# The first layer of the key and value compressor as a two-tap filter of three products, with GpSimd making the differences

## What was changed

The blocks are taken in pairs. With e = s(2m), o = s(2m+1) and e' = s(2m+2), block 2m is (A+B) o + A (e - o), and block 2m+1 is (A+B) o + B (e' - o). So a half is now 24 matmuls with 2x64 columns (2x33 for the prompt) in place of 16 with 2x127 (2x65). GpSimd makes A+B once, and for each of the groups of a half (2 or 4) the two differences, 128x248 or 128x256 elements each, one after the other. VectorE joins the three products in three operations for each half and writes `hid`, where ScalarE now applies the gelu in place. The larger operands take the place of `qB`, which is stored to DRAM ahead of the stores of the new rows, and loaded again after half 16. Some semaphores are replaced by the chains of their engines.

```diff
--- before
+++ after
...
+        q_spill = nc.dram_tensor("q_spill", [P, NH * T], F32, kind="Internal").ap()
...
             sp_units(sp, phases["ab_n"], [wcols(w, N_COLS[j // 2] + P * (j % 2), P) for j in range(10)])
 
+            sp.wait_ge(a_ps, 16)
+            sp.dma_start(q_spill, qB[:, :, :].rearrange("p h t -> p (h t)")).then_inc(q_mv, 16)
...
-        xp = at("xp", R_X + H, [P, 4, SEQ])
+        xp = [at("xp0", R_G + 3 * H, [P, 3, 8, 2, 64]), at("xp1", R_X + H, [P, 3, 8, 2, 64])]
+        wab = [at("wab0", R_G + 3 * H + 12288, [P, 8, P]), at("wab1", R_X + H + 12288, [P, 8, P])]
         w1c = at("w1c", R_X + A + H, [P, 2, 16, P])
...
-        hid = at("hid", R_H + 29536, [P, 2, 2 * NCMP_S])
+        hid = at("hid", R_H + 29536, [P, 2, 2, 128])
         w2c = at("w2c", R_H + 31584, [P, 2, 64])
         pe_rows = at("pe_rows", R_H + 32096, [32, P])
+        p2s = at("p2s", R_H + 32096, [P, 2, 64])
...
+        MADE_ONCE = 4
+
+        def made(x):
+            return MADE_ONCE + 2 * (half_groups(x)[-1][0] + 1)
+
+        def pairs_of(x):
+            return 33 if x < 2 else 64
+
+        def differences(eng, x):
+            c, k = divmod(x, 2)
+            even, odd, diff = xp[k][:, 0, :, :, :], xp[k][:, 1, :, :, :], xp[k][:, 2, :, :, :]
+            for gi, h, g in half_groups(x):
+                eng.wait_ge(m_xp, gi + 1)
+                lo, hi = (0, 31) if h == 0 else (31, 63)
+                eng.tensor_tensor(diff[:, :, g, lo:hi], even[:, :, g, lo + 1:hi + 1], odd[:, :, g, lo:hi], ALU.subtract)                    .then_inc(m_df, 1)
+                eng.wait_ge(m_df, MADE_ONCE + 2 * gi + 1)
+                m = slice(32 * h, 32 * h + (33 if c == 0 else 32))
+                eng.tensor_tensor(even[:, :, g, m], even[:, :, g, m], odd[:, :, g, m], ALU.subtract).then_inc(m_df, 1)
...
             pool.wait_ge(unit_done, AB_END)
+            pool.wait_ge(q_mv, 16)
+            for k in range(2):
+                pool.memset(xp[k][:, 2, :, :, :], 0.0).then_inc(m_df, 1)
+            pool.wait_ge(m_w, 48)
+            for k in range(2):
+                pool.tensor_tensor(wab[k][:, :, :], w1c[:, k, 0:8, :], w1c[:, k, 8:16, :], ALU.add).then_inc(m_df, 1)
+            pool.wait_ge(m_pv, 4)
+            pool.wait_ge(m_df, MADE_ONCE)
+            for x in range(5):
+                differences(pool, x)
             pool.wait_ge(g_sst, 16)
             pool.wait_ge(g_so, 1)
             hv = hatt[:, :, 0:SEQ].rearrange("p h (c t) -> p c h t", t=P)
             pool.memset(hv[:, :, :, 0:64], 0.0).then_inc(g_z, 1)
-            for c in range(NT + 1):
-                low(c)
+            differences(pool, 5)
+            differences(pool, 6)
+            for c in range(NT):
+                differences(pool, 7 + c)
+                if c >= 1:
+                    low(c - 1)
+            differences(pool, 15)
+            low(NT - 1)
+            low(NT)
+            differences(pool, 16)
+            differences(pool, 17)
...
+            def joined(x):
+                c, k = divmod(x, 2)
+                n = pairs_of(x)
+                dve.wait_ge(m_h, x + 1)
+                if c >= 1:
+                    dve.wait_ge(m_o, c)
+                both = psum[:, 2 + k, 256:384].rearrange("p (g m) -> p g m", g=2)[:, :, 0:n]
+                s, v = link("dve", dve.tensor_copy(p2s[:, :, 0:n], both))
+                dve.wait_ge(s, v)
+                for z in range(2):
+                    own_ = psum[:, 2 + k, 128 * z:128 * z + 128].rearrange("p (g m) -> p g m", g=2)[:, :, 0:n]
+                    dst = hid[:, k, :, :].rearrange("p g (m z) -> p z g m", z=2)[:, z, :, 0:min(n, 64)]
+                    ins = dve.tensor_tensor(dst, own_, p2s[:, :, 0:n], ALU.add)
+                    if z == 0:
+                        link("dve", ins)
+                ins.then_inc(m_hp, 1)
...
                 update(l, 0)
+                if l >= 3:
+                    joined(l - 3)
...
+            joined(4)
             outputs(1)
...
                 normed(c)
+                joined(6 + c)
             gated(NT - 1)
+            joined(14)
             outputs(6)
             permute(NB, 0)
             permute(NB, 1)
+            joined(15)
             dve_keys(dve)
+            joined(16)
             outputs(7)
             dve_keys_low(dve)
+            joined(17)
             outputs(8)
...
-                    act.activation(xp[:, 2 * k + g, :].rearrange("p (e n) -> p e n", e=8)[:, :, 64 * half:64 * half + 64],
-                                   psum[:, gi % 2, :].rearrange("p (n e) -> p e n", e=8), ACT.Copy)\
+                    act.activation(xp[k][:, 0:2, :, g, 32 * half:32 * half + 32],
+                                   psum[:, gi % 2, :].rearrange("p (m z e) -> p z e m", z=2, e=8), ACT.Copy)\
                         .then_inc(m_xp, 1)
...
-                act.wait_ge(m_h, x + 1)
+                act.wait_ge(m_hp, x + 1)
                 if c == 0:
-                    act.activation(hbias[:, k:k + 1], psum[:, 2 + k, 64:65], ACT.Copy).then_inc(m_be, 1)
-                    act.wait_ge(m_be, k + 1)
-                    src = psum[:, 2 + k, 0:130].rearrange("p (g n) -> p g n", g=2)[:, :, 0:n]
-                else:
-                    act.wait_ge(m_o, c)
-                    src = psum[:, 2 + k, 0:2 * n].rearrange("p (g n) -> p g n", g=2)
-                act.activation(hid[:, k, 0:2 * n].rearrange("p (g n) -> p g n", g=2), src, ACT.Gelu_apprx_tanh,
+                    s, v = link("act", act.activation(hbias[:, k:k + 1], hid[:, k, 0, 64:65], ACT.Copy))
+                    act.wait_ge(s, v)
+                act.activation(hid[:, k, :, 0:n], hid[:, k, :, 0:n], ACT.Gelu_apprx_tanh,
                                bias=hbias[:, k:k + 1]).then_inc(m_hg, 1)
...
+            act.wait_ge(q_mv, 16)
             pairs(0)
...
-                n = NCMP_P + 2 if c == 0 else NCMP_S
+                n = pairs_of(x)
                 follow = half_groups(x + 1) if x + 1 < HALVES else []
                 pe.wait_ge(m_xp, half_groups(x)[-1][0] + 1)
-                if c >= 1:
-                    pe.wait_ge(m_hg, x - 1)
-                xv = xp[:, 2 * k:2 * k + 2, :].rearrange("p g (e n) -> p g e n", e=8)
-                o = psum[:, 2 + k, 0:2 * n].rearrange("p (g n) -> p g n", g=2)
+                if c == 0:
+                    pe.wait_ge(m_df, made(x))
+                else:
+                    pe.wait_ge(m_hp, x - 1)
+                terms = ((256, wab[k], 0, 1), (0, w1c[:, k, :, :], 0, 0), (128, w1c[:, k, :, :], 8, 2))
                 for q in range(4):
-                    for j in range(4 * q, 4 * q + 4):
-                        s = j // 8
-                        last = pe.matmul(o, w1c[:, k, j, :], xv[:, :, j % 8, s:s + n], start=(j == 0), stop=(j == 15))
+                    for i in range(6 * q, 6 * q + 6):
+                        c0, weights, first, operand = terms[i // 8]
+                        j = i % 8
+                        if i == 8:
+                            pe.wait_ge(m_df, made(x))
+                        o = psum[:, 2 + k, c0:c0 + 128].rearrange("p (g m) -> p g m", g=2)[:, :, 0:n]
+                        last = pe.matmul(o, weights[:, first + j, :], xp[k][:, operand, j, :, 0:n],
+                                         start=(j == 0), stop=(j == 7))
                     if q == 3:
                         last.then_inc(m_h, 1)
...
+            q_back = q_spill.rearrange("p (h t) -> p h t", h=NH)
+            sp.wait_ge(q_mv, 16)
+            sp.wait_ge(m_h, 17)
+            sp.dma_start(qB[:, :, 0:2 * P], q_back[:, :, 0:2 * P]).then_inc(q_mv, 16)
+            sp.dma_start(qB[:, :, 2 * P:T], q_back[:, :, 2 * P:T]).then_inc(m_kn, 16)
...
             pe.wait_ge(m_cm, 2)
+            pe.wait_ge(q_mv, 32)
...
+            act.wait_ge(q_mv, 32)
             act_queries(act, 0)
```

More of the change, by code:

```diff
@@ L811, in build @@
         a_wg = sem("gate_weights_landed")
-        a_wgh = sem("gate_weights_high")
         a_wgs = sem("gate_weights_split")
@@ L817, in build @@
         s_lb0 = sem("lower_bound_shifted")
-        s_lbr = sem("lower_bound_ready")
         s_lm = sem("level_masks")
@@ L915, in dve_gate_weights @@
             dve.wait_ge(a_wg, 16)
-            dve.memset(fold[:, :], 0.0).then_inc(a_wgh, 1)
+            link("dve", dve.memset(fold[:, :], 0.0))
             dve.tensor_copy(wgs[:, :, 24:32], zeroc[:, 0:1].unsqueeze(2).to_broadcast([P, KT, 8])).then_inc(a_wgs, 1)
-            dve.tensor_copy(wgs[:, :, 0:24], wg_raw[:, :, :]).then_inc(a_wgh, 1)
-            dve.wait_ge(a_wgh, 2)
+            s, v = link("dve", dve.tensor_copy(wgs[:, :, 0:24], wg_raw[:, :, :]))
+            dve.wait_ge(s, v)
             dve.tensor_copy(fold[0:24, :], ident[0:24, 0:24]).then_inc(a_wgs, 1)
@@ L932, in dve_bounds @@
             dve.wait_ge(s, v)
-            dve.tensor_scalar(lbound[:, 1, :], lbound[:, 0, :], -1.0, 1.0, ALU.mult, ALU.add).then_inc(s_lbr, 1)
```

(22 more changed lines are left out.)

## The computation

```python
segs = kv[:, :nseg * CMP_STRIDE].reshape(B, nseg, CMP_STRIDE, 2, N_KV_B, HD_B)
blocks = jnp.concatenate([segs[:, j:j + n_cmp] for j in range(r)], axis=2)      # r = 2
blocks = blocks + pe.transpose(1, 0, 2)[:, :, None, :]
flat = blocks.transpose(0, 1, 3, 4, 2, 5).reshape(B, n_cmp, 2, N_KV_B, CMP_BLOCK * HD_B)
hid = jax.nn.gelu(jnp.einsum('bnkgf,kfh->bnkgh', flat, w1))
return jnp.einsum('bnkgh,khd->bnkgd', hid, w2)
```

## The kernel as it stood

| quantity | value |
|---|---|
| median of 3 runs | 2916.55 us (2914.92 to 2917.1) |
| the profiled execution, its own time | 2917.17 us |
| span of its profile | 2915.4 us |
| TensorE busy | 2804.9 us, 96% of the span |
| GpSimd busy | 1008.8 us, 35% |
| hidden product (L1484) busy | 132.0 us |
| 383 to 445 us: TensorE, VectorE, ScalarE, GpSimd busy | 60.46, 46.18, 28.17, 0.00 us of 62 |
| 490 to 600 us: the same | 109.05, 34.68, 54.87, 9.94 us of 110 |
| a store of 4128 KB from SBUF to DRAM, issue to landing | 12.9 us |

### One profiled run, no edit

The page is one execution under the profiler, slowest core; times in us unless marked ns, Lnnn a source line. Parts: engine busy times, 40 slices in busy tenths (PEclk is TensorE's granted clock), DMA queues, the critical chain, the costliest instruction groups (busy, mean ns, idle before and its releaser), DMA issues.

```text
span 2915.4 us, 49271 instructions
## 1 busy us (share of the span) xinstructions
PE 2804.9 (96%) x21195; PEld 2672.6 (92%) x21195; DVE 1190.1 (41%) x1244; ACT 625.0 (21%) x1092; POOL 1008.8 (35%) x484
## 2 busy tenths in 40 slices
PE   7999989999898799999999999999999999999998
PEld 7999878876776599999999999999999999999998
DVE  5121273345543215444334444416335434444345
ACT  4100044546665302000110001211111110001102
POOL 6342100100002444444344444533554434444340
PEclk9999999989999899999999999999999999999999
DMA  5111243200103531111111111311211111111111
GB/s 182 45 45 49 87 138 94 90 31 2 74 2 131 174 109 44 51 44 44 50 43 50 43 45 48 123 38 50 93 39 52 44 51 43 47 46 43 50 50 58
DMA packets 204235, 185.46 MB, mean 64 GB/s; under 512 B 8013, under 2 KB 185426, under 8 KB 202362
## 3 DMA queue, kind: packets, MB, share of 16 engines
q1 hardware_dynamic: 193290, 160.28, 17.6%
q0 software_dynamic: 4608, 16.78, 1.5%
q10 hardware_dynamic: 6192, 6.29, 0.8%
HBM read 162.41 MB, written 25.09 MB: 64 GB/s over the span
## 4 chain that ended last, share of the span: by engine, by line
PE 79%; issue 8%; DVE 6%; ACT 2%; POOL 2%; DMA 2%; SPq 0%; POOLq 0%; DVEq 0%; ACTq 0%
PE psum L266 49%; PE psum L476 6%; PE psum L298 5%; PE psum L1484 4%; PE psum L1890 2%; PE psum L286 2%; DVE xlo L338 2%; PE psum L1864 2%; POOL whl L237 1%; PE psum L1827 1%; PE psum L1468 1%; DMA wrow<-in_state_win_kv 1%; POOL whl L240 1%; DVE nmax L1993 1%; PE psum L313 1%
## 5 line engine op out<-in xcount | busy, mean ns | idle before, releaser
L266 PE MATMUL psum<-xhi,whl 128*128 128x344 f32 x4656 | 864.0, 320 | 1.3 <-ACT vCs L692 0.6
L237 POOL TENSOR_TENSOR whl<-wraw,zeroc 128x1024 fp32r<-128x1024 f32 x186 | 372.9, 2005 | 1172.2 <-PE psum L266 815.1
L266 PEld LDWEIGHTS psum<-xhi,whl 128*128 128x128 f32 x4656 | 756.2, 188 | 2.3 <-issue 2.1
L240 POOL TENSOR_TENSOR whl<-wraw,whl 128x1024 fp32r<-128x1024 f32 x186 | 501.6, 2697 | 14.6
L266 PE MATMUL psum<-xlo,whl 128*128 128x344 f32 x2328 | 494.1, 321 | 0.0
L266 PE MATMUL psum<-ahi,whl 128*128 128x344 f32 x2304 | 427.5, 320 | 0.2
L266 PEld LDWEIGHTS psum<-xlo,whl 128*128 128x128 f32 x2328 | 394.1, 189 | 0.0
L266 PEld LDWEIGHTS psum<-ahi,whl 128*128 128x128 f32 x2304 | 373.2, 188 | 4.4 <-DVE ftmp L558 3.7
L545 DVE CAST ahi<-frel 128x1032 fp32r<-128x1032 f32 x64 | 170.7, 2667 | 476.3 <-ACT frel L522 475.8
L520 ACT ACTIVATE frel<-psum 128x1032 f32<-128x1032 f32 x64 | 66.1, 1033 | 1231.9 <-PE psum L266 1190.0
L558 DVE TENSOR_TENSOR ftmp<-psum,fscale 128x1032 f32<-128x1032 f32 x127 | 156.3, 1231 | 307.7 <-PE psum L266 247.3
(11 more groups left out here) (430 smaller groups left out, 3062.7 us busy)
## 6 DMA issues: line engine op xcount, KB each, us to landing
wraw<-in_w_ffn SPq DMA_DIRECT2D x128, 512.0 KB, 3.8
rows<-in_cache_cmp_kv SPq DMA_DIRECT2D x128, 128.0 KB, 2.5
wraw<-in_w_in_ab SPq DMA_DIRECT2D x26, 512.0 KB, 3.7
hT<-h_spill SPq DMA_DIRECT2D x8, 1032.0 KB, 8.1
wraw<-in_w_in_c SPq DMA_DIRECT2D x16, 512.0 KB, 3.9
h_spill<-hT SPq DMA_DIRECT2D x4, 1032.0 KB, 8.3
h_spill<-hT SPq DMA_DIRECT2D x1, 4128.0 KB, 12.9
wrow<-in_state_win_kv SPq DMA_DIRECT2D x4, 1024.0 KB
```

Source lines behind the costliest of these rows:

```text
L237: pool.tensor_tensor(whl[:, s, 0, :], raw, zeroc[:, 0:1].to_broadcast([P, UNIT]), ALU.add).then_inc(w_hi, 1)
L240: pool.tensor_tensor(whl[:, s, 1, :], raw, whl[:, s, 0, :].bitcast(F32), ALU.subtract).then_inc(w_ready, 1)
L266: last = pe.matmul(psum[:, 3 * bset + c, 0:TC], w, rhs[ah][:, k0 + k, c * TC:(c + 1) * TC], start=(k == 0 and n == 0), stop=(k == kn - 1 a ...
```

## Measured

The edit hardly moved the run time (+0.37%).

The kernel takes 2928.19 us (median of 4, 2920.23 to 2932.74) against 2915.74 us of the kernel before (2910.74 to 2917.1): a ratio of 1.0037, 95% interval 1.0025 to 1.0049. It is slower by 12 us where 13 us faster was forecast.

What follows compares the result with a forecast made beforehand. TensorE was taken to set the end where the change acts: 18 us from the last 12 halves, less 2, plus 4 between the levels, less 0.8, less 6, made 13 us faster, 2903 us, between 2892 and 2917.

Steps and rivals of the forecast that it cites:

- A half of a sample falls from 6.88 to 5.34 us of TensorE: Hidden product: 24 new matmuls are 48 records, 5.34 us, so each of 16 sample halves gives back 1.5 us of TensorE.
- the last 12 of the 14 halves: Last 12 halves: 18 us gained, less 2 us for halves 14 to 17, where GpSimd just keeps up.
- Each half of the prompt falls by perhaps 0.6 us: Hidden product of the prompt: its two halves give back perhaps 0.6 us of TensorE each.
- GpSimd keeps up, a difference takes about 0.72 us: Halves: eight differences with waits take 6.5 to 7 us, hidden in the chunk loop, just keeping up in halves 14 to 17.
- the rival that was named: GpSimd differences take 1.29 us each, the loop gains nothing, 2926 us with the store; chance of slower overall 0.09.
- Between the levels 4 us are gained: Halves between the levels, with VectorE also on the chain: 4 us credited instead of 7.
- The join costs 0.8 us a half there: Between the levels: VectorE is on the chain and the join adds about 0.8 us for each half.
- GpSimd is idle, so its work is free: Where the change acts GpSimd is idle; its subtractions were priced from its own rows, about 0.72 us each.
- The store of the queries costs 6 us: Queue ahead of the new rows' stores: half of 4128 KB adds about 6 us, put on TensorE in full.
- The last join costs 0.8 us: Ahead of the attention: the last join adds 0.8 us.

Runs made afterwards that it cites:

- the filler: Kernel after the change plus matmuls of the identity into unread PSUM where TensorE waits in the levels: 2917.09 us, 0.9998 of the kernel before.

## Afterwards

### Why the prediction was wrong

The main cause of the slower time is TensorE's clock in the levels of the recurrence, the work between the projection and the chunk loop. From the first product of the levels to the product of the sample states it is now 101.2 us, 23.2 us more. TensorE was busy there for 83.0 us in place of 68.4, and idle for 18.2 in place of 9.6. Its work had not grown: with the gelu moved behind ScalarE's own work and idle matmuls in the gaps, at a mean granted clock of 0.98, the same work took 68.5 us. So 14.6 of the 23.2 us are the same work going slower, in part at 1.2 GHz in place of 2.4, and 8.6 us are longer waits. With 49 idle matmuls in the gaps, and nothing else changed, the kernel went from 1.0037 to 0.9998 of the kernel before, 11 us.

The Trainium skill describes the like for waits on DMA in "TensorE: Matmul & The Clock Gate", section "HAM oscillation — how this bites in real kernels": a wait inside a loop lets the engine throttle, and the next tile starts at the lower rate. The traces agree for a wait on ScalarE: after a wait of 3.48 us the same two matmuls took 2.07 us, and 1.12 us ahead of it. Which waits bring the clock down is not settled here. With the store of the queries alone it fell to 0.55 from 386 to 393 us behind a wait of 2.17 us and one of 1.12 us, and the kernel before has waits of the same lengths and kept 1.00.

Point by point:

- *A half of a sample falls from 6.88 to 5.34 us of TensorE.* Right: 5.36 us. From the sample product on, where TensorE is the limit, the kernel gained 18.5 us; 16 were forecast for the last 12 of the 14 halves in that stretch.
- *Each half of the prompt falls by perhaps 0.6 us.* Wrong: in the run with the idle matmuls and the gelu moved the two took 12.5 us, 8.7 before, so nearly 2 us more each. A record with 66 columns takes 0.116 us and one with 130 columns 0.122 us, and there are 96 records in place of 64.
- *GpSimd keeps up, a difference takes about 0.72 us.* Right in effect: 0.75 to 0.81 us, and TensorE does not wait for it in the chunk loop. The price of the rival that was named, 1.29 us for each difference, did not come; that its 2926 us lie near the measured 2928 is chance.
- *Between the levels 4 us are gained* (for halves 0 to 5; halves 4 and 5 lie behind the levels in the stretches above). This is the step that failed: 23.2 us were lost. The gain in TensorE's work was not there, for what the two halves of the first sample gave, the prompt's two took: 24.25 us of hidden product before and 24.69 after, the latter at a clock of 0.98. The waits were priced with the join's 0.8 us a half and grew by 8.6 us. And the clock was put at nothing; in this profile it cost 14.6 us.
- *The join costs 0.8 us a half there.* On VectorE it cost 0.6 to 0.8 us, but the prediction counted VectorE's time alone and not the order: the gelu waits for the join, and ScalarE's permutes and decays stand behind the gelu. The first permute started at 405.3 us, TensorE waited 3.48 us for it. With the gelu alone moved behind them the kernel took 1.0003 of the kernel before, 10 us less than the change; in the levels of its profile, 4.5 us of that are waits and 5.7 us TensorE's work at a higher clock (0.88 from 386 to 456 us in place of 0.77).
- *GpSimd is idle, so its work is free.* Not where VectorE updates in SBUF: kE took 3.36 us beside the sum A+B, and 1.21 us when GpSimd's instructions were cut to one element. That cut brought half 0 some 3 us nearer to the levels' start, and the kernel 6 us. The Trainium skill says in "SBUF — State Buffer", section "Who interferes with whom", that a VectorE instruction with two inputs in SBUF contends with a GpSimd instruction that reads SBUF; the trace agrees with 3.36 against 1.21 us.
- *The store of the queries costs 6 us.* Right in size: put alone into the kernel before it cost 7 us. By the profiles 4.5 of them come ahead of the levels, where TensorE's wait is 7.9 us in place of 2.9, and 2.6 in the levels, where the clock falls for a while; the prediction had only the wait.
- *The last join costs 0.8 us.* It cost 2.5 us: from the last hidden product to the attention's first scores it is 6.0 us in place of 3.5. The join stands behind VectorE's last operations on the keys (two of 1.29 us together), and the gelu behind the join.

These shares overlap: the filler gave 11 us, the gelu's place 10 us, both together 16 us. Taking waits away does not by itself bring the clock back. With the gelu moved and GpSimd's instructions cut to one element, the longest waits were gone, and TensorE still ran at a mean of 0.61 from 386 to 428 us in the execution that was profiled. With the filler and the gelu moved the kernel is 5 us faster than before, against the 13 forecast. What is left between the two was not taken apart further; the halves of the prompt, the contention and the last join are in it, and some of the filler's own time may be.

### What to carry to other kernels

Fewer columns are not less time for every matmul: here 24 matmuls with 66 columns took longer than 16 with 130, since a record cost about the same at 66 and at 130 columns (0.116 and 0.122 us). Read the cost of a record of the new size from a trace before counting columns.

An engine that is busy 97% of a stretch (TensorE was, for 60.5 of 62 us, from 383 to 445 us before the change) can still lose time there when a change makes other engines slower or later. For TensorE the loss can be larger than the waits, because the work behind them may run at the lower clock: split the growth of a stretch into busy and idle time, read the granted clock by short stretches, and try a few idle matmuls in the gaps before judging a change. When an operation gets a new input, read what stands behind it in its engine's order, for that waits too.

### What was not expected of the hardware

A wait of 1.45 us was followed by the lower clock in one run (transposes of 1.06 us in place of 0.60), where the same place filled with matmuls kept 2.4 GHz. With the store of the queries alone the clock fell behind a wait of 2.17 us and one of 1.12 us, and in the kernel before it did not behind waits of the same lengths; why is open. Two kernels varied more than the others: the one with the gelu moved and GpSimd cut took 2906.86 to 2923.66 us in ten runs, the one with the filler alone 2908.57 to 2925.96 us in twelve, and the kernel before 2912.09 to 2923.6 us in 27. And the part of the program that no kernel here altered, from the attention's start to the end, lasted 2293 to 2302 us in eight profiles, so that single profiles can hide a difference of 9 us.
